# A hybrid decoder trunk: the recurrence's sigmoids as tanh of half the argument

**Profiler page.** How to read it: one execution, slowest core, us unless ns; L and a number is a source line. 1 busy time by engine, 2 the same in 40 slices (tenths; PEclk the granted TensorE clock), 3 DMA queues, 4 the chain that set the end, 5 groups by cost and what they waited for, 6 DMA issues and landing times.

```text
span 3081.8 us, 34263 instructions
## 1 busy us (share of the span) xinstructions
PE 2493.5 (81%) x10640; PEld 1633.8 (53%) x10640; DVE 2160.8 (70%) x5500; ACT 1908.0 (62%) x4128; POOL 1291.1 (42%) x1254
## 2 busy tenths in 40 slices
PE   8969799899898777778787778777878778888787
PEld 6446554344465766666576667666567522222222
DVE  0337668998656878778666788787866767777664
ACT  1434344786445888888666888888767644444443
POOL 0014244454334455445433455455534444444442
PEclk9989899999999988888888899888989899999999
DMA  8029999999999999999999999999999999999997
GB/s 287 13 95 425 368 420 412 387 374 384 425 423 427 420 402 409 396 388 383 420 423 426 426 410 403 413 390 393 404 423 424 417 427 427 427 424 424 427 421 323
DMA packets 192662, 1194.80 MB, mean 388 GB/s; under 512 B 21345, under 2 KB 28513, under 8 KB 54753
## 3 DMA queue, kind: packets, MB, share of 16 engines
q0 software_dynamic: 147456, 1073.81, 84.4%
q1 hardware_dynamic: 45024, 118.82, 10.0%
HBM read 1189.38 MB, written 2.10 MB: 387 GB/s over the span
## 4 chain that ended last, share of the span: by engine, by line
PE 34%; DMA 28%; ACT 18%; DVE 16%; issue 4%; POOL 1%; DVEq 0%; SPq 0%; POOLq 0%; ACTq 0%
DMA region_g<-in_uv_dram,experts 25%; PE ps L1844 12%; DVE region_g L1322 8%; ACT region_g L951 5%; PE ps L1672 4%; PE ps L1850 4%; PE ps L1733 2%; ACT L943 2%; ACT region_a L944 2%; DMA region_a<-in_keys_dram 1%; PE ps L1704 1%; PE ps L1701 1%; ACT region_a L943 1%; DMA region_a<-in_w_even_dram 1%; ACT L935 1%
## 5 line engine op out<-in xcount | busy, mean ns | idle before, releaser
L677 POOL DMA_INDIRECT region_g<-in_uv_dram,experts x1024 | 1162.4, 1135 | 1556.5 <-PE ps L1850 697.4
L1322 DVE CUSTOM_DVE_ANT_0 region_g<-region_g,region_h 128x1024 f32<-128x1024 f32 x1024 | 1256.2, 1230 | 538.7 <-DMA region_g<-in_uv_dram,experts 530.2
L1844 PE MATMUL ps<-region_g,x_res 128*128 128x512 f32 x1856 | 907.6, 621 | 176.0 <-ACT x_res L956 169.7
L1850 PE MATMUL ps<-ident,region_g 128*128 128x128 f32 x4096 | 611.6, 300 | 282.0 <-ACT region_g L951 270.4
L943 ACT ACTIVATE region_a<-region_a 128x1 f32<-128x1 f32 x1024 | 204.4, 200 | 843.8 <-DVE region_a L1322 838.8
L1850 PEld LDWEIGHTS ps<-ident,region_g 128*128 128x128 f32 x4096 | 524.9, 155 | 378.0 <-ACT region_g L951 336.5
L1844 PEld LDWEIGHTS ps<-region_g,x_res 128*128 128x128 f32 x1856 | 338.4, 195 | 665.0 <-ACT x_res L956 370.1
L951 ACT ACTIVATE region_g<-region_g,region_a 128x1024 f32<-128x1024 f32 x512 | 588.5, 1149 | 16.7
L944 ACT ACTIVATE region_a<-region_a,gate 128x1 f32<-128x1 f32 x1024 | 301.7, 295 | 33.2
L1672 PE MATMUL ps<-region_a 128*128 128x256 f32 x1024 | 253.7, 394 | 8.9 <-DMA region_a<-in_keys_dram 7.7
L1672 PEld LDWEIGHTS ps<-region_a 128*128 128x128 f32 x1024 | 198.5, 200 | 56.2 <-issue 23.5
(11 more groups left out here) (243 smaller groups left out, 2447.1 us busy)
## 6 DMA issues: line engine op xcount, KB each, us to landing
region_a<-in_w_q_dram SPq DMA_DIRECT2D x32, 1024.0 KB, 19.1
region_a<-in_w_odd_dram SPq DMA_DIRECT2D x32, 1024.0 KB, 9.9
region_g<-in_uv_dram,experts POOLq DMA_INDIRECT x1024, 13.6
region_g<-in_w_even_dram SPq DMA_DIRECT2D x8, 1024.0 KB, 11.6
region_a<-in_w_even_dram SPq DMA_DIRECT2D x8, 1024.0 KB, 16.2
region_a<-in_w_out_o_dram SPq DMA_DIRECT2D x8, 1024.0 KB, 12.0
region_a<-in_keys_dram SPq DMA_DIRECT2D x32, 128.0 KB, 24.7
region_g<-in_w_out_e_dram SPq DMA_DIRECT2D x4, 1024.0 KB, 5.0
```

What stands on the lines that cost most here:

```text
L677: g.indirect_dma_start(out=gath[:, s % NBUF, :], out_offset=None, in_=uv[s // (2 * PHASE)], in_offset=bass.IndirectOffsetOnAxis(ap=experts ...
L1322: v.tensor_tensor_reduce(out=u_, in0=u_, in1=XNr[n // P_HEADS % 3], scale=1.0, scalar=0.0, op0=ALU.mult, op1=ALU.add, accum_out=dots[:, c: ...
L1844: i = t.matmul(PS[:, j, :], diag[:, pe_n(s) % NBUF, :], gath[:, s % NBUF, D_MODEL + j * 512:D_MODEL + (j + 1) * 512], start=first, stop=last)
L1850: i = t.matmul(PS[:, c // 4, c % 4 * P:(c % 4 + 1) * P], gath[:, s % NBUF, D_MODEL + c * P:D_MODEL + (c + 1) * P], ident, start=first and ...
```

**Old kernel.**

| What | Before |
|---|---|
| Profiled execution, time | 3083.92 us |
| Its span | 3081.8 us |
| TensorE busy | 2493.5 us (81%) |
| VectorE busy | 2160.8 us (70%) |
| ScalarE busy | 1908.0 us (62%) |
| GpSimd busy | 1291.1 us (42%) |
| Gathers' queue, moved | 1073.81 MB, 84.4% of 16 DMA engines' span |
| Read from HBM over the span | 387 GB/s |

**Task.**

```python
def hgrn2_recurrence(q, f_logits, i, lb):
    fg = lb + (1.0 - lb) * jax.nn.sigmoid(f_logits.astype(jnp.float32))
    log_f = jnp.log(fg)
    k = 1.0 - fg
    ...

def odd_mixer(h, w_in, lb, norm_w, w_out):
    q, f, i, g = jnp.split(h @ w_in, 4, axis=-1)
    o = hgrn2_recurrence(jax.nn.silu(q), f, i, lb)
    o = rmsnorm(o, norm_w.reshape(C_HEADS, C_HEAD_DIM)) * jax.nn.silu(g).reshape(B_, S_, C_HEADS, C_HEAD_DIM)
    return o.reshape(B_, S_, C_WIDTH) @ w_out

def peer(x, w_q, sub_keys, u_tab, v_tab):
    ...
        u = u_tab[experts]
        v = v_tab[experts]
        act = jax.nn.gelu(jnp.einsum('td,thkd->thk', xb, u))
        return jnp.einsum('thk,thkd->td', gate * act, v)
```

**Change tried.** Each sigmoid of the recurrence is replaced by tanh of half its argument, since sigmoid(x) = (1 + tanh(x/2))/2. The forget gate's half goes into the bound and its complement; for q and g the 1 is added in VectorE's product, which becomes one instruction with a scalar, and their halves go into the mean square's scale and the norm weights (a quarter, once).

```diff
                 pool.wait_ge(small_in, 16 * 8)
+                link(g.tensor_scalar(hgcol[:], hgcol[:], 0.25, None, ALU.mult))
...
-                    link(a.activation(fgr, PS[:, 2, HALF:2 * HALF], ACT.Sigmoid))
-                    a.activation(qs, PS[:, 2, 0:HALF], ACT.Sigmoid)
-                    a.activation(v3(gsb[:, h % 2, :], 2), gi[:, :, P:2 * P], ACT.Sigmoid)
+                    link(a.activation(fgr, PS[:, 2, HALF:2 * HALF], ACT.Tanh, scale=0.5))
+                    a.activation(qs, PS[:, 2, 0:HALF], ACT.Tanh, scale=0.5)
+                    a.activation(v3(gsb[:, h % 2, :], 2), gi[:, :, P:2 * P], ACT.Tanh, scale=0.5)
...
-                                         scale=P ** -0.5, accum_out=ost[:, t:t + 1])
+                                         scale=0.5 * P ** -0.5, accum_out=ost[:, t:t + 1])
...
-                    link(v.tensor_scalar(lb[:, 1, :], lb[:, 0, :], -1.0, 1.0, ALU.mult, ALU.add))
+                    link(v.tensor_scalar(lb[:, 1, :], lb[:, 0, :], -0.5, 0.5, ALU.mult, ALU.add))
+                    link(v.tensor_scalar(lb[:, 0, :], lb[:, 0, :], 0.5, 0.5, ALU.mult, ALU.add))
...
-                    v.tensor_tensor(qs, PS[:, 2, 0:HALF], qs, ALU.mult)
+                    v.scalar_tensor_tensor(qs, qs, 1.0, PS[:, 2, 0:HALF], ALU.add, ALU.mult)
                     gs = v3(gsb[:, h % 2, :], 2)
-                    v.tensor_tensor(gs, gi[:, :, P:2 * P], gs, ALU.mult).then_inc(qg_free.sem, 1)
+                    v.scalar_tensor_tensor(gs, gs, 1.0, gi[:, :, P:2 * P], ALU.add, ALU.mult).then_inc(qg_free.sem, 1)
```

**Forecast.** The prediction took a race between the gathers and ScalarE to bound the kernel around the heads. Of 41 us of vanished table loads it put 0.4 on the path, 16 us, giving 3068 us, range 3052 to 3086.

**After the run.** Run time went down by 1.1%.

The changed kernel takes 3048.84 us (median of 4 runs, 3047.04 to 3053.3) against 3084.38 us before (median of 4 runs by now): ratio 0.9886, 95% interval 0.9873 to 0.9898, so 35.5 us faster. The profiled execution took 3053.3 us, the longest of the four, with a span of 3051.6 us.

What follows compares the result with a forecast made beforehand.

Steps and rivals of the forecast that it cites:

- Direction and the loads: Around each head's sigmoids: faster at 0.66; tanh in GELU's resident table (8 in 10), so 16 x 2 loads, 41 us, vanish.
- The length of a load: On ScalarE in each head: the sigmoids' table load and the reload of GELU's table take 1.28 us each.
- The upper bound: Two stretches with heads: gathers at 422 GB/s instead of 399 and 409 would win 41 us, no more.
- most of such a gap is absorbed: Gathers around a head wait up to 6.65 us; up to eight in flight hide most, leaving 41 x 0.4 = 16 us.
- some 18 us: Around a head: time after which gathers land, with up to eight in flight.
- a race between the gathers and ScalarE: In the heads' stretches: bounds the kernel; DMA engines busy throughout, ScalarE busy 387 of 450 us.
- The rival of the prediction: In the heads: tanh outside GELU's table, loads stay, fused products cost 0.2 us more each; about 3090 us, slower 0.08.

**Why the prediction was right and wrong.**

The main cause: the loads stood ahead of the gate and the logarithm, for which VectorE stands still in program order. Without them VectorE stands still 41.8 us less in the heads (its waits for ScalarE's gate, logarithm and exponentials: 101.5 us before, 59.7 us after), and the kernel became 35.5 us faster, 3084.38 to 3048.84 us. With no load put back, but the logarithm one slot later in ScalarE's order, the kernel took 3086.2 us, the time of before.

- **Direction and the loads: right.** The prediction took it at 8 in 10 that tanh lies in the table that GELU has resident, so that 32 loads of 1.283 us vanish. What the traces show is the loads, and those went as it said: 112 instead of 128 stand ahead of GELU (L943), none instead of 16 ahead of the gate (L891), 1283 ns each. In the first head after the change the tanh starts at 1032.30 us and the next GELU at 1034.56 us, with no load between them or since the GELU at 1030.69 us. With the loads alone put back, by a one-column sigmoid ahead of the tanhs, the kernel took 3085.09 us, so they are the whole gain.
- **The length of a load: right.** It is 1283 ns at every line that has loads, in all eight traces, and next to nothing stands around it: in the kernel before ScalarE was idle for 0.3 us in all ahead of the 16 loads at L891, the one at 1029.39 us starts 0.02 us after the end of the row weight ahead of it (1028.22 + 1.15), and the activation behind it starts at 1030.68 us, 0.01 us after its end.
- **The upper bound: right.** The prediction put no more than 41 us into what the heads cost the gathers, from 399 and 409 GB/s against 422 in two stretches with heads. The gain of 35.5 us stays below it, and the rates rose to 414 and 420 GB/s. The second stretch held some 160 us before its first head; with 403 GB/s from 1755 to 2155 us alone the bound comes to 42.5 us, much the same.
- **The step that failed: "most of such a gap is absorbed".** The prediction took up to eight gathers in flight to hide 0.6 of the 41 us, giving 16 us and 3068 us. Measured, 35.5 / 41.1 = 0.86 of it was on the path, and 3048.84 us lies below the range of 3052 to 3086 us. Its "some 18 us" to landing fits the gather that the chain shows from 1024.76 us on, at 18.35 us; the median from 1025 to 1475 us was 10.1 us. That gathers in flight absorb most of a gap was the author's estimate, and there was next to no wait for rows that they could have shortened: in the first stretch with heads VectorE waited 1.0 us of 450 us for a gathered row before the change (from 1025 to 1475 us, kernel before):

```profile
DVE region_g L1322 <- DMA region_g<-in_uv_dram,experts: 1.0, 3, 0.5
```

  In the second group of heads it was 2.0 us, from 1755 to 2155 us; the 52.6 us from 1595 to 1755 us lie ahead of its first head. The rows had landed. What was short was the passing of work between VectorE and ScalarE: while VectorE stands for the logarithm it makes no dot product, and ScalarE can then run out of rows to weigh. That shows where the logarithm alone was put later: ScalarE waited for dot products 35.1 us more than in the changed kernel (218.2 against 183.1 us), and the kernel took 37 us more. With the change itself ScalarE's wait did not fall (167.8 us before, all from 1020 to 2170 us); there it was VectorE's that did. After the change VectorE's wait for rows in the first stretch is 11.4 us, so now rows come late at times:

```profile
DVE region_g L1323 <- DMA region_g<-in_uv_dram,experts: 11.4, 16, 1.5
```

- **What the prediction looked at instead.** It saw a race between the gathers and ScalarE, busy for 387 of 450 us, and the loads as work taken from ScalarE. Work alone is not what counts: 32 loads in the last 256 slots, where no head runs, left the kernel at 3051.39 us; 30 loads in the third slot behind the exponentials cost some 12.6 us (3061.15 us); 30 in the slot behind the logarithm 22.8 us (3073.11 us), as VectorE then waited for the exponentials 68.1 us instead of 41.7 us; 32 ahead of the gate and the logarithm 35 us. And the kernel before became 12 us faster with every load kept, when VectorE's running sum, which waits for the logarithm, was put behind one more dot product (ratio 0.9961).
- **The price of the wait.** 35.2 us by the ratio for 41.8 us of waits is 0.84 us per us. By it the loads behind the logarithm should have won (101.5 - 85.4) x 0.84 = 13.5 us over the kernel before, and did 12.3 us; the running sum put later (101.5 - 88.7) x 0.84 = 10.8 us, and did 12.0 us. The loads behind the exponentials should have won 33.9 us and did 22.5 us: there the loads cost time by a way that was not settled, and how much of the 35.5 us came that way is open too. The waits are those of one execution each, and that of the running sum put later took 3078.35 us where the median is 3070.75 us, so the agreement is not to be taken closer than some us.
- **The rival of the prediction: wrong.** It feared that tanh would lie outside GELU's table, so that the loads stay, and that VectorE's fused products would cost 0.2 us more each, its author's guess, for about 3090 us. The 32 loads went, and the fused products take 412 to 413 ns where the plain ones took 416 to 418 ns.

**What to carry to other kernels.**

When one stream of work passes through two engines in turn and each runs in program order, look for the waits of one for the other inside a side job (here VectorE for ScalarE's logarithm): loads ahead of such a result cost 0.85 of their length here (35 of 41.1 us), and elsewhere 0.6 of it (22.8 of 38.5 us, behind the logarithm), a third (12.6 of 38.5 us, behind the exponentials), or nothing that could be measured (where no head runs). Before counting on transfers in flight to hide a gap, read how long the first consumer waits for them in that stretch; if it is near zero, there is little for them to hide (here 1.0 of 450 us, and 0.86 of the loads' time was on the path). Where a trace shows one function behind another with no load between, as tanh behind GELU here, that function is worth choosing between calls of the other (32 loads fewer), and order is worth as much as work: one slot's difference in the place of the logarithm was worth the whole change.

**What was not expected of the hardware.**

- Tanh ran behind the approximate GELU with no load between in all 16 heads (L891: 16 loads before, none after), and took as long as the sigmoid: 384 and 378 ns for the second and third activation of a head (128x256 from PSUM) with either function. The first took 364 ns as tanh and 384 ns as a sigmoid, which stood directly behind a table load.
- 32 table loads, 41 us of ScalarE, cost nothing that could be measured where ScalarE was busy for less than half of the time (261.0 of 603 us, from 2425 to 3028 us in the changed kernel; 3051.39 against 3048.84 us, with overlapping runs).
- A reordering that added no work lost 38 us, (1.001 - 0.9886) x 3084.6, while ScalarE's busy time over the whole execution stayed the same (1863.8 against 1863.7 us).
